# Eight PSUM banks instead of three for the prompt phase's rotating sums

### What does this kernel compute?

```python
xn = _rmsnorm(x, g_mix)
z = xn @ w_in
x_l, x_m, o_m, i_m, f_m, g_l, g_m = jnp.split(z, SPLITS, axis=-1)
xl_c, new_lconv = _causal_conv(x_l, conv_l, lru_cw, lru_cb)      # width 4
y_l, new_h = _rg_lru(xl_c, h_l, lru_wa, lru_ba, lru_wx, lru_bx, lru_lam)
# _rg_lru: r, i = sigmoid(x @ w_a), sigmoid(x @ w_x) per block of 128;
#   a = exp(-8 r softplus(-lam)); h_t = a_t h_{t-1} + sqrt(1 - a^2) i x
y_m, ... = _mlstm(x_m, o_m, i_m, f_m, ...)   # 4 heads of 256, chunkwise
merged = sigmoid(g_l) * y_l + sigmoid(g_m) * y_m
x = x + merged @ w_out
x = x + (silu(_rmsnorm(x, g_ffn) @ w_gate) * (_rmsnorm(x, g_ffn) @ w_up)) @ w_down
x = x + sigmoid(_rmsnorm(x, g_ple) @ w_ple_gate) * (p @ w_ple)
return _rmsnorm(x, final_g)
```

### Which lines change?

The prompt phase's calls of `nbank(0, 3)` become `nbank(*KNOB["pbanks"])` with `"pbanks": (0, 8)`; there are 13 such calls. The banks of the chunk loop stay where they were, so that both now use banks 3 to 7. The scheduler keeps the start and end times that it works out, and `MARKS` records the number of operations at the start of each stage while the program is built; neither is read by anything in the kernel.

```diff
+MARKS = []
+KNOB = {"pbanks": (0, 8)}
...
+        self.start_t = [0.0] * n
+        self.fin_t = fin
...
+            self.start_t[op.idx] = st
...
         def sweepP(wb, w, evac, rhs, nk=8):
             for mi in range(w // 128):
                 for nt in range(4):
-                    b = nbank(0, 3)
+                    b = nbank(*KNOB["pbanks"])
                     for kc in range(nk):
                         MM(PS[:, b, :], wb[:, kc, mi * 128:(mi + 1) * 128], rhs[:, kc, nt * 512:(nt + 1) * 512], kc == 0, kc == nk - 1)
                     evac(mi, nt, PS[:, b, :])
...
         for h in range(4):
+            MARKS.append((f"P_h{h}_prep", len(S.ops)))
...
             for nt in range(4):
-                b = nbank(0, 3)
+                b = nbank(*KNOB["pbanks"])
                 MM(PS[:, b, :], esel[:, h, :], gEm[:, nt * 512:(nt + 1) * 512], True, True)
                 CP("act", emb[:, nt * 512:(nt + 1) * 512], PS[:, b, :])
...
                 for nt in range(4):
                     ns = slice(nt * 512, (nt + 1) * 512)
-                    b = nbank(0, 3)
+                    b = nbank(*KNOB["pbanks"])
                     MM(PS[:, b, :], wa_bf[:, n, :], xlcb[:, ns], True, True)
                     ACT(rr[:, ns], PS[:, b, :], AF.Sigmoid, bias=LBA[:, n:n + 1])
-                    b = nbank(0, 3)
+                    b = nbank(*KNOB["pbanks"])
                     MM(PS[:, b, :], wx_bf[:, n, :], xlcb[:, ns], True, True)
                     ACT(ii[:, ns], PS[:, b, :], AF.Sigmoid, bias=LBX[:, n:n + 1])
```

More of the change, by code:

```diff
@@ L517, in build @@
     load_tiles("norm", None, xnS, [16])
+    MARKS.append(("S", len(S.ops)))
     zs, _ = AR.alloc((NIN,), F32, parts=NS)
@@ L530, in build @@
     bcn = [0]
+    MARKS.append(("S_chain", len(S.ops)))
     def bcload(src_flat, n, t=None):
@@ L724, in c0_load @@
             st_C[bsm].rearrange("h (p r) e -> p h (r e)", r=2), f"c0_{bsm % 2}")
+    MARKS.append(("S_loop", len(S.ops)))
     c0_load(0)
@@ L768, in build @@
     try:
+        MARKS.append(("P", len(S.ops)))
         wcfg["n"] = 3
@@ L935, in build @@
                 raise _Stop()
+            MARKS.append((f"P_h{h}_loop", len(S.ops)))
             MSET("dve", Caug, 0.0)
@@ L998, in build @@
                 raise _Stop()
+            MARKS.append((f"P_h{h}_gate", len(S.ops)))
             for c0 in (2 * D + h * 256, 4 * D + 8 + h * 256):
@@ L1007, in build @@
                 raise _Stop()
+            MARKS.append((f"P_h{h}_lru", len(S.ops)))
             for mi in range(2):
@@ L1043, in build @@
             raise _Stop()
+        MARKS.append(("D", len(S.ops)))
         AR.top = PB
@@ L1088, in normD @@
                     STT("dve", xsl(dstP, dstS, kc, nt), xsl(xres, xresS, kc, nt), gcols[:, kc:kc + 1], rst[:, 0:w_], ALU.mult, ALU.mult)
+        MARKS.append(("D_norm2", len(S.ops)))
         normD(G2C, xn, xnS)
+        MARKS.append(("D_ffn", len(S.ops)))
         for f0, nf in ((0, 12), (12, 10)):
@@ L1115, in build @@
                     TTo("dve", xr, PS[:, b, 0:w_], xr, ALU.add)
+        MARKS.append(("D_norm3", len(S.ops)))
         normD(G3C, xn, xnS)
@@ L1143, in build @@
                     TTo("dve", xr, xr, sg2[:, 0:w_], ALU.add)
+        MARKS.append(("D_final", len(S.ops)))
         normD(GFC, xres, xresS)
```

### Where does the old version spend its time?

The page is one execution under the profiler, slowest core; times in us unless marked ns, Lnnn a source line. Parts: engine busy times, 40 slices in busy tenths (PEclk is TensorE's granted clock), DMA queues, the critical chain, the costliest instruction groups (busy, mean ns, idle before and its releaser), DMA issues.

```text
span 2196.5 us, 24793 instructions; the slowest of 8 cores (2169.0 to 2196.5 us)
## 1 busy us (share of the span) xinstructions
PE 1518.4 (69%) x7468; PEld 714.2 (33%) x7468; DVE 960.7 (44%) x1534; ACT 785.1 (36%) x1524; POOL 180.2 (8%) x224
## 2 busy tenths in 40 slices
PE   0447756677357674677446764488999999997785
PEld 0112233243122431234112431253444444443333
DVE  0254464574455634665446644225222222224455
ACT  0130043565345744456435643424211001104244
POOL 1221100000110101000110101000000100010000
PEclk9657866688676787677777786579999999998897
DMA  9867962101320032200332032432123433233103
GB/s 86 154 89 207 280 179 68 6 1 15 15 20 5 6 15 19 15 1 11 20 19 25 1 21 20 74 79 30 21 38 37 44 36 49 35 37 55 30 1 155
DMA packets 152565, 110.88 MB, mean 50 GB/s; under 512 B 73908, under 2 KB 133316, under 8 KB 152372
## 3 DMA queue, kind: packets, MB, share of 16 engines
q0 software_dynamic: 105408, 61.91, 23.4%
q1 hardware_dynamic: 47028, 47.39, 8.1%
HBM read 127.56 MB, written 26.84 MB: 70 GB/s over the span
## 4 chain that ended last, share of the span: by engine, by line
PE 45%; DVE 18%; ACT 13%; DMA 12%; issue 8%; SPq 2%; POOL 2%; DVEq 0%; ACTq 0%; POOLq 0%
PE PS L345 44%; ACT A L358 8%; DVE A L368 7%; DVE A L365 5%; DMA A<-xp 3%; ACT L358 3%; DMA A<-st_C 3%; SPq L399 2%; DVE A L385 2%; ACT A L378 2%; DMA A<-w_ffn_up 2%; DVE A L373 2%; POOL A L365 2%; DMA A<-w_in 1%; PE PS L348 1%
## 5 line engine op out<-in xcount | busy, mean ns | idle before, releaser
L345 PE MATMUL PS<-A 128*128 128x512 bf16 (+10 forms) x6970 | 1423.4, 360 | 487.5 <-ACT A L358 180.0
L345 PEld LDWEIGHTS PS<-A 128*128 128x128 bf16 (+5 forms) x6970 | 633.5, 106 | 1266.3 <-issue 798.8
L358 ACT ACTIVATE A<-PS 128x512 f32<-128x512 f32 (+4 forms) x423 | 193.2, 465 | 522.3 <-PE PS L345 273.2
L365 DVE TENSOR_TENSOR A<-A 128x512 f32<-128x512 f32 (+6 forms) x291 | 202.6, 699 | 301.0 <-ACT A L358 259.5
L358 ACT ACTIVATE A<-A 128x128 f32<-128x128 f32 (+11 forms) x563 | 254.3, 485 | 217.1 <-DVE A L365 128.4
L368 DVE SCALAR_TENSOR_TENSOR A<-A 128x128 f32<-128x128 f32 (+7 forms) x309 | 228.3, 785 | 52.8 <-ACT A L358 46.4
L365 DVE TENSOR_TENSOR A<-PS,A 128x16 f32<-128x16 f32 (+5 forms) x286 | 136.9, 490 | 244.1 <-PE PS L345 202.7
L348 PE MATMUL PS<-A 128*128 128x128 f32 (+3 forms) x498 | 102.8, 364 | 179.5 <-DVE A L373 90.3
L365 DVE TENSOR_TENSOR A<-A,PS 128x512 bf16<-128x512 f32 (+3 forms) x150 | 87.7, 584 | 289.0 <-PE PS L345 251.7
L378 ACT COPY A<-PS 128x512 f32<-128x512 f32 (+4 forms) x164 | 86.6, 531 | 336.9 <-PE PS L345 289.7
L358 ACT ACT_TABLE_LOAD x95 | 121.9, 1283 | 181.4 <-DVE A L365 103.5
(11 more groups left out here) (30 smaller groups left out, 169.7 us busy)
## 6 DMA issues: line engine op xcount, KB each, us to landing
A<-st_C SPq DMA_DIRECT2D x16, 1024.0 KB, 9.0
A<-xp SPq DMA_DIRECT2D x32, 512.0 KB, 3.8
o_sC<-A POOLq DMA_DIRECT2D x16, 1024.0 KB, 11.4
A<-w_in POOLq DMA_DIRECT2D x10, 1024.0 KB, 11.9
y_p<-A SPq DMA_DIRECT2D x16, 512.0 KB, 2.7
A<-w_in POOLq DMA_DIRECT2D x12, 512.0 KB, 6.4
A<-w_ffn_gate POOLq DMA_DIRECT2D x11, 512.0 KB, 7.7
A<-w_ffn_up POOLq DMA_DIRECT2D x11, 512.0 KB, 6.8
```

Source lines behind the costliest of these rows:

```text
L345: return S.add("pe", lambda e: e.matmul(out, lhsT=lhsT, rhs=rhs, start=start, stop=stop), rd, [out], cost=c)
L358: return S.add("act", lambda e: e.activation(out, in_, func, **kw), aps(in_, bias, scale), aps(out, accum_out), cost=220.0 + 0.75 * nfree( ...
L365: return S.add(eng, lambda e: e.tensor_tensor(out, in0, in1, op), [in0, in1], [out], cost=((100.0 + 1.0 * nfree(out)) if eng != "pool" els ...
```

### What were the times without the change?

| | |
|---|---|
| time of three runs | 2187.94 us (2187.58 to 2189.51) |
| time of the profiled execution, and its span | 2198.28 us, 2196.5 us |
| TensorE busy | 1518.4 us (69%) |
| VectorE busy | 960.7 us (44%) |
| ScalarE busy | 785.1 us (36%) |
| chain that ended last | PE 45%, DVE 18%, ACT 13%, DMA 12% |

### What was predicted before the run?

No engine was taken as full; a chain through one row of buffers sets the time. Savings of 29, 24 and 12 us sum to 65 us, giving 2123 us, between 2090 and 2163.

### Did it help?

The edit saved 6.1% of the run time.

| | before | after |
|---|---|---|
| time, median | 2190.93 us (10 runs beside the change) | 2053.49 us (9 runs) |
| ratio after/before, 95% interval | | 0.9387 (0.9365 to 0.941) |
| profiled execution, span | 2196.5 us | 2048.0 us |
| TensorE, VectorE, ScalarE busy | 1518.4, 960.7, 785.1 us | 1467.4, 952.4, 766.5 us |

The account below looks back on a forecast made before the run.

Parts of the forecast that it names:

- 29 us in the recurrence: Recurrence blocks: the next block's 32 matmuls move into TensorE's idle stretch before the scan's merges, about 7 us per head.
- 24 us at the three passages: Passage to the next head: 32 of the sweep's 68 matmuls run ahead, saving 8 us, three times.
- the allowance: First head's sweep behind the gate scans and fp32 broadcasts that can run ahead: 12 us, an estimate without a row.
- the chunk loop gains nothing: Chunk loop, 63 us a head: no gain, because its own banks 3 to 7 are now shared.
- The feared opposite: Prompt sums ahead of the loop's matmuls lengthen four loops by 19 us each: 76 us, time 2199 us; slower 0.07.

### Why was the prediction right on the mechanism and wrong on the size?

**The cause.** TensorE takes its matmuls in the order that the scheduler fixed, and with three banks it stood still when three sums waited to be read. With eight it runs ahead through such waits, and the scheduler, which sees the freed banks, draws up another order. In the recurrence 32 matmuls that had waited 16.21 us for the merges behind a scan are now done before that scan. With eight banks for the recurrence and each head's first projection alone the kernel was 77 us faster than before, with eight banks for prep alone 54 us, for the gate sums alone 9 us; the full change measured 134 us (ratio 0.9387, 0.9365 to 0.941). That the three add up to 140 us does not make them independent: the first two shorten one wait, and took 27.7 and 30.6 us off the passages from head to head alone, but 44.4 us together, while the gate sums were worth 17.5 us (9 to 26) beside the others.

The Trainium skill (Perfetto Trace Analysis, section Optimizing Tensor Performance, Matmuls) says that independent groups of matmuls should rotate through different banks, so that reading one out overlaps the next group. The trace agrees, and shows that the number of banks counts: three banks, rotating too, left a wait of 16.21 us that eight take away.

**The steps that failed.** The forecast of 65 us had three terms: 29 us in the recurrence, 24 us at the three passages from a head's last scan to the next head's chunk loop, and 12 us allowed for the first head and the broadcasts. The first held. The sum failed where it put the chunk loops and the gate sums behind them at nothing (39 us measured on one core), where it counted in the passage only the matmuls that move ahead (44.4 us measured), and in the allowance (25.3 us).

**Right: the recurrence.** Foretold were 29 us for four heads, from 23.0 us between a scan's end and the next convolution's end down to the 15.7 us of VectorE's work. Measured: 14.75 us, and 32.9 us over four heads. The 15.7 us counted all four passes of the convolution alike, at 2.4 us; the first took 1.34 us.

**Wrong in size: the passage to the next head.** Foretold were 8 us each, because half of the next projection could run ahead; measured 14.8 us each (44.4 us for three). The step that failed is that the passage would shrink by what the matmuls move ahead, as if the convolution behind them started that much earlier. It starts 1.9 us earlier, since all eight conversions of the projection now go ahead of it on VectorE, four of them before the change. The rest sits further down. First before, then after (head 1 to 2; the mark from which both are counted, the start of GpSimd's squaring in the last recurrence block, is at 871.54 and 799.27 us; line numbers are five higher after), timeline rows of the second convolution's last passes, the exponentials of the broadcast sums, the second SiLU and the first k conversion:

```profile
918.09 7.26 DVE L368 SCALAR_TENSOR_TENSOR A<-A 128x2048 f32<-128x2048 f32 x3
...
927.13 4.57 ACT L358 ACTIVATE A<-PS,A 128x128 f32<-128x128 f32 x11
...
933.01 1.91 ACT L358 ACTIVATE A<-A 128x2048 bf16<-128x2048 f32 x1
...
940.21 0.69 DVE L379 CAST A<-PS 128x512 bf16<-128x512 f32 x1 [1.26 <-PE PS L345]
```

```profile
842.05 6.65 ACT L363 ACTIVATE A<-PS,A 128x128 f32<-128x128 f32 x16
842.07 7.26 DVE L373 SCALAR_TENSOR_TENSOR A<-A 128x2048 f32<-128x2048 f32 x3
...
850.70 1.91 ACT L363 ACTIVATE A<-A 128x2048 bf16<-128x2048 f32 x1
...
853.44 1.29 DVE L384 CAST A<-PS 128x512 bf16<-128x512 f32 x2 [3.51 <-PE PS L350]
```

Counted from the marks, the convolution ends 3.7 us earlier, the SiLU starts 10.0 us earlier, the k conversion 14.5 us, the chunk loop 16.5 us. Before, the fp32 sums that broadcast the gates over the partitions came so late that 11 exponentials stood between the convolution and the SiLU; now all 16 run beside the convolution. Two changes reach this wait: with eight banks for the recurrence and the first projection alone the three passages fell by 27.7 us, with eight for prep alone by 30.6 us, together by 44.4 us.

**Wrong: the first head.** The prediction allowed 12 us without a row, for the first head's projection and all broadcasts. The stretch up to the first chunk loop fell by 25.3 us, 22 us as a mean over the eight cores.

**Wrong: "the chunk loop gains nothing".** The forecast put the loops, 63 us each in its cut, at nothing, because their banks are now shared, and had no term for the gate sums made behind them. The loops and the stretch behind them gave 39 us in the trace (11.4 and 27.6). The next convolution waits for the last of the gate and projection matmuls behind the loop. In head 2 their long run (112 matmuls, 24.33 us) began 15.5 us and ended 39.8 us behind the loop's last cast before the change; after it (134 matmuls, 28.76 us) it began 3.9 us and ended 32.6 us behind that cast. Three things stood in front: full banks, the last chunk's division behind table switches on ScalarE, and VectorE's clearing of the next head's state, which waits for an output transfer. None alone is worth much: eight banks for the gate sums alone, with 83 table loads instead of 95, 9 us; a second buffer for the loop's state, with which VectorE's clearing waits for nothing, alone 4 us; both 13 us. With all other stages on eight banks, the gate sums' banks were worth 17.5 us; with the gate sums left at three the stretch behind the loops still lost 14 of its 27.6 us. The loops, 201 us before and 189 us after, took 200 us with the gate sums alone left at three and 201 us with prep alone left there. Why they need both, and what the rest of the 39 us owes to each of the three things, no run shows.

The Trainium skill (ScalarE: Activation LUTs, section What ACT_TABLE_LOAD costs) gives about 1283 ns for a table load, whatever the set. The trace agrees on the load: 1283 ns on average over 95 of them before the change and 83 after.

**Waits or order?** The static order is drawn up from the same dependences as the waits, so more banks also change every queue. With eight banks, but in the order that the scheduler makes for three, the kernel was 32 us faster (0.9856, 0.9836 to 0.9875): about a quarter of the gain came with shorter waits in nearly the old order, and the rest only with the new order. The old order could not be kept to the letter where a wait on a shared bank forced another, and the loops grew by 9.5 us there.

**Not taken apart: the clock.** With the same 7468 matmuls, TensorE was busy for 1518.4 us on the slowest core before the change and for 1467.4 us after it. The mean granted clock over the eight cores was 0.816 before, 0.829 after, and 0.798 with eight banks in nearly the old order. Part of this lies in the passage. Just ahead of the fp32 broadcasts TensorE had stood idle for 1.84 and 3.10 us before the change, and 16 of them took 14.72 us at a granted clock of 0.51, close to the lower of its two levels (1.2 and 2.4 GHz). After it TensorE ran into them without a break, and 16 took 7.83 us at 0.85. Windows of the two stretches, before, then after (us; TensorE, its weight loads, VectorE, ScalarE and GpSimd busy; granted clock; DMA share; GB/s):

```profile
917.15:931.87 14.72, 14.01 (x16) 4.74 (x16) 8.75 (x7) 6.75 (x19) 0.00 (x0) 0.51 0.15 12
```

```profile
830.37:838.20 7.83, 7.83 (x17) 3.17 (x16) 6.77 (x5) 3.73 (x10) 0.00 (x0) 0.85 0.59 27
```

So in the passage the shorter waits and the faster clock came together. No run holds the clock fixed, and how much of the 134 us it gave is open.

**The feared opposite** was that sharing banks 3 to 7 would lengthen each loop by 19 us. With the change the loops became 2.9 us shorter each; with eight banks in nearly the old order they grew by 2.4 us each.

### What carries over to other kernels?

When a sum's bank is held by a reader that waits for something slow, count how many further sums could be made meanwhile, and give the rotation that many banks, even if another stage uses them at another time. Then follow the wait beyond the first operation that starts earlier: the exponentials and conversions behind it may gain more than the matmuls. Where a list scheduler makes the order, a change of dependences moves all queues, so price the waits and the new order apart.

### What was not expected of the hardware?

The number of table switches on ScalarE did not decide the time here: a kernel with 101 loads of 1283 ns (all stages but the gate sums on eight banks) ran 117 us faster than the one with 95, and one with 83 (only the gate sums) 9 us faster. The granted clock of TensorE hardly showed in the chunk loop: head 2's loop took 49.43 us at a mean of 0.59 of full speed before and 48.13 us at 0.75 after, with TensorE busy 37.30 us and 32.14 us; the orders differ too, so this is no price of the clock by itself. In the passage it did show: 16 fp32 broadcast matmuls took 14.72 us at 0.51 before and 7.83 us at 0.85 after.
